# Causal masking of two attention branches: a GpSimd select on the probabilities in place of a VectorE add on the scores

### What is the reference?

```python
def causal_block_attention(q, k, v, log_decay=None):
    ...
    def attend(qb, qpos, kk, vv, kpos, qdec=None, kdec=None):
        s = jnp.einsum('bqhd,bkhd->bhqk', qb, kk, preferred_element_type=jnp.float32) * scale
        if qdec is not None:
            s = s + jnp.swapaxes(qdec, 1, 2)[..., :, None] - jnp.swapaxes(kdec, 1, 2)[..., None, :]
        s = jnp.where(kpos[None, :] <= qpos[:, None], s, -jnp.inf)
        p = jax.nn.softmax(s, axis=-1).astype(vv.dtype)
        return jnp.einsum('bhqk,bkhd->bqhd', p, vv)
    ...
```

### What was edited?

For FOX and MLA the mask of VectorE on the score tile goes away, and ScalarE waits for TensorE's scores alone. Behind the exponential, GpSimd runs an `affine_select` on the same at most 128 columns of `pt` that writes 0 where the key lies after the query, and the product waits for that. The select stands in GpSimd's list at the position of the "ST" step. SWA and the masks of the 16 first queries stay as they are.

```diff
--- before.py
+++ after.py
@@ -556,6 +556,7 @@
     extras_loaded = S("extra_rows_loaded")
     extras_placed = S("extra_rows_placed")
     query_doubled = S("query_doubled")
+    probs_masked = S("probs_masked")
     key_doubled = S("key_doubled")
     latent_high = S("latent_high_part")
     latent_ready = S("latent_ready")
@@ -920,6 +921,21 @@
                                 began["last"] = (pool_step.sem, pool_step.n)
                         settled()
                         pool.sem_inc(extras_placed.sem, extras_placed.tick((l, j)))
+                    elif s[0] == "ST":
+                        _, j, e, t, place = s
+                        br, p = JOBS[j]
+                        if br == SWA:
+                            continue
+                        k0, nk, q0, nq = key_tile(br, t)
+                        n = min(P * t + P - q0, nq)
+                        i = pt_slot(j, e, t)
+                        pool.wait_ge(probs_ready.sem, probs_ready.at(l, j, e, t))
+                        settled()
+                        nc.gpsimd.affine_select(out=pt[0:nk, i, 0:n], in_=pt[0:nk, i, 0:n], pattern=[[1, n]],
+                                                compare_op=ALU.is_ge, fill=0.0, base=q0 - P * t,
+                                                channel_multiplier=-1).then_inc(
+                            probs_masked.sem, probs_masked.tick((l, j, e, t)))
+                        began["last"] = (probs_masked.sem, probs_masked.n)
                     elif s[0] == "ones":
                         j = s[1]
                         pool.wait_ge(scores_ready.sem, scores_ready.at(l, j - 2, 1, 4))
@@ -1255,7 +1271,10 @@
                         br, p = JOBS[j]
                         k0, nk, q0, nq = key_tile(br, t)
                         i = pt_slot(j, e, t)
-                        act.wait_ge(scores_masked.sem, scores_masked.at(l, j, e, t))
+                        if br == SWA:
+                            act.wait_ge(scores_masked.sem, scores_masked.at(l, j, e, t))
+                        else:
+                            act.wait_ge(scores_ready.sem, scores_ready.at(l, j, e, t))
                         before = pt_before(j, e, t)
                         if before is not None:
                             act.wait_ge(product_done.sem, product_done.at(l, *before))
@@ -1575,7 +1594,10 @@
                                 pe.wait_ge(heads_copied.sem, heads_copied.at(l, j, 0))
                             elif j > 0:
                                 pe.wait_ge(heads_copied.sem, heads_copied.at(l, j - 1, 1))
-                        pe.wait_ge(probs_ready.sem, probs_ready.at(l, j, e, t))
+                        if br == SWA:
+                            pe.wait_ge(probs_ready.sem, probs_ready.at(l, j, e, t))
+                        else:
+                            pe.wait_ge(probs_masked.sem, probs_masked.at(l, j, e, t))
                         vals = vx[:, v % 2, t, e * HD:e * HD + P]
                         c = q0 - META
                         ins = nc.tensor.matmul(heads_out[:, c:c + nq], vals, pt[:, i, 0:nq], start=t == 0, stop=t == 4)
@@ -1968,11 +1990,9 @@
                         _, j, e, t, place = s
                         br, p = JOBS[j]
                         k0, nk, q0, nq = key_tile(br, t)
-                        if br == SWA:
-                            n, a = nq, CC_T0 if t == 0 else CC_BAND
-                        else:
-                            a = CC_TRI + q0 - P * t
-                            n = min(P * t + P - q0, nq)
+                        if br != SWA:
+                            continue
+                        n, a = nq, CC_T0 if t == 0 else CC_BAND
                         sc = banks[place["bank"]][0:nk, 0:n]
                         dve.wait_ge(scores_ready.sem, scores_ready.at(l, j, e, t))
                         nc.vector.tensor_tensor(sc, sc, cst[0:nk, a:a + n], ALU.add).then_inc(
```

### Where does the old version spend its time?

One profiled execution on the slowest core, in us unless ns is written; L12 is line 12 of the kernel. 1 busy time (PEld: TensorE's weight loads), 2 busy tenths in 40 slices (PEclk: granted clock), 3 DMA queues, 4 the chain that ended last, 5 costly groups with the idle time before them and its releaser, 6 DMA issues.

```text
span 1995.8 us, 36508 instructions
## 1 busy us (share of the span) xinstructions
PE 1924.6 (96%) x14436; PEld 1825.4 (91%) x14436; DVE 1156.3 (58%) x2121; ACT 764.1 (38%) x1466; POOL 1023.2 (51%) x1306
## 2 busy tenths in 40 slices
PE   7899999999999999999998999999999999999999
PEld 7889998888999999999998899988889999999887
DVE  7665576786564666552246654767865656566411
ACT  5465566555223222220134556666552232222100
POOL 7656454453354545544576564544534545545553
PEclk9999999999999999999999999999999999999999
DMA  4212211211232322333232121211111322322332
GB/s 148 75 45 64 64 54 43 63 45 54 64 119 85 104 87 85 96 94 97 86 107 75 43 65 58 60 43 64 45 52 64 129 88 93 96 95 88 103 95 95
DMA packets 44803, 156.32 MB, mean 78 GB/s; under 512 B 5012, under 2 KB 5268, under 8 KB 44504
## 3 DMA queue, kind: packets, MB, share of 16 engines
q1 hardware_dynamic: 44488, 153.75, 24.4%
q10 hardware_dynamic: 144, 0.22, 0.0%
HBM read 149.63 MB, written 4.26 MB: 77 GB/s over the span
## 4 chain that ended last, share of the span: by engine, by line
PE 79%; DVE 12%; ACT 5%; issue 3%; POOL 1%; DMA 0%; DVEq 0%; ACTq 0%; POOLq 0%
PE ps L1350 20%; PE ps L1353 20%; PE ps L1355 20%; PE ps L1581 5%; PE ps L1365 2%; PE ps L1361 2%; PE ps L1369 2%; PE ps L1364 2%; DVE rstd L1684 1%; PE ps L1494 1%; PE ps L1533 1%; DVE osum L1986 1%; DVE ps L1955 1%; PE ps L1539 1%; ACT square L1023 1%
## 5 line engine op out<-in xcount | busy, mean ns | idle before, releaser
L812 POOL TENSOR_TENSOR wl<-raw,wh 128x256 fp32r<-128x256 f32 x1076 | 796.1, 771 | 754.5 <-DVE wh L1663 747.2
L1350 PE MATMUL ps<-xh,wh 128*128 128x264 f32 (+1 forms) x2880 | 811.2, 303 | 16.8 <-DVE wl L1743 9.4
L1353 PE MATMUL ps<-xl,wh 128*128 128x264 f32 (+1 forms) x2880 | 764.1, 285 | 0.0
L1355 PE MATMUL ps<-xh,wl 128*128 128x264 f32 (+1 forms) x2880 | 584.7, 284 | 0.0
L1350 PEld LDWEIGHTS ps<-xh,wh 128*128 128x128 f32 x2880 | 547.0, 190 | 36.8 <-issue 22.3
L1353 PEld LDWEIGHTS ps<-xl,wh 128*128 128x128 f32 x2880 | 547.2, 190 | 17.1 <-issue 9.2
L1355 PEld LDWEIGHTS ps<-xh,wl 128*128 128x128 f32 x2880 | 451.1, 190 | 0.0
L1663 DVE CAST wh<-raw 128x1024 fp32r<-128x1024 f32 x270 | 202.1, 749 | 175.6 <-PE ps L1350 92.5
L1978 DVE TENSOR_TENSOR ps<-ps,cst 128x128 f32<-128x128 f32 (+6 forms) x240 | 75.2, 315 | 153.7 <-PE ps L1539 112.3
L1581 PE MATMUL ps<-pt,vx 128*128 128x512 f32 (+7 forms) x480 | 158.4, 410 | 2.7 <-ACT pt L1267 2.5
L1267 ACT ACTIVATE pt<-ps 128x256 f32<-128x256 f32 (+5 forms) x224 | 77.9, 363 | 102.7 <-DVE ps L1978 101.7
(11 more groups left out here) (192 smaller groups left out, 3407.7 us busy)
## 6 DMA issues: line engine op xcount, KB each, us to landing
raw<-weights SPq DMA_DIRECT2D x270, 512.0 KB, 3.5
h<-tokens SPq DMA_DIRECT2D x4, 528.0 KB, 6.9
h<-tokens SPq DMA_DIRECT2D x8, 264.0 KB, 4.9
residual<-h SPq DMA_DIRECT2D x8, 264.0 KB, 4.6
h<-residual SPq DMA_DIRECT2D x8, 264.0 KB, 5.6
out<-h SPq DMA_DIRECT2D x8, 256.0 KB, 4.4
cst<-constants SPq DMA_DIRECT2D x1, 1048.0 KB
extra<-positions SPq DMA_DIRECT2D x18, 4.1 KB
```

The lines of the kernel that those rows point to most:

```text
L812: ins = nc.gpsimd.tensor_tensor(wl[c % SPLIT][:, part], raw[:, c % RAW, part], wh[c % SPLIT][:, part].bitcast(F32), ALU.subtract)
L1350: a = nc.tensor.matmul(out, a_hi, x_hi[:, sl], start=first, stop=False)
L1353: nc.tensor.matmul(out, a_hi, x_lo[:, sl], start=False, stop=False)
L1355: ins = nc.tensor.matmul(out, a_lo, x_hi[:, sl], start=False, stop=last)
```

### How fast was the old version?

| | |
|---|---|
| median of 3 runs | 1996.79 us (1996.41 to 1997.28) |
| the profiled execution, own time | 1997.64 us |
| its span in the profile | 1995.8 us |
| TensorE matmuls (PE) busy | 1924.6 us, 96% |
| VectorE (DVE) busy | 1156.3 us, 58% |
| ScalarE (ACT) busy | 764.1 us, 38% |
| GpSimd (POOL) busy | 1023.2 us, 51% |
| chain that ended last | PE 79%, DVE 12%, ACT 5%, issue 3%, POOL 1% |
| granted TensorE clock, share of full speed | 0.993 |

### What did the forecast say?

TensorE was taken to bound the kernel. Waits of 16 us in FOX jobs and 8 us in MLA jobs, less 6 us from VectorE, gave +18 us, 2015 us, 8 times in 10 between 2000 and 2034.

### Faster or slower?

The edit cost 3.4% of the run time.

The changed kernel takes 2063.67 us (2061.27 to 2067.23) against 1996.69 us: ratio 1.0335, 95% interval 1.0323 to 1.0347. It is 67 us slower, more than three times the 18 us forecast and far above the range of 2000 to 2034 us.

A forecast was written before the change was run, and what follows sets the result against it.

The forecast's parts named there:

- The mechanism: GpSimd's program-order queue before the select: a weight-chunk split holds it 2.8 us; the select itself takes 0.2 to 0.4 us.
- the second FOX job as its sample: Second FOX job: tile 0's product could start near 121.9 instead of 119.78, about 2 us wait; tile 3's select just fits.
- The term of the waits: Products waiting for selects: 8 FOX jobs at about 2 us, 16 us; 8 MLA jobs at about 1 us, 8 us.
- The credit for VectorE: 160 of VectorE's 240 masks removed, about 48 us busy time; some 6 us credited through maxima and casts coming sooner.

### Why was the prediction wrong?

**The main cause.** The select that GpSimd now runs on the probabilities waits in GpSimd's list behind longer work, and TensorE waits for it: of the growth of the profiled span, 69.7 us, 43.1 us are idle time of TensorE and 26.6 us are matmuls that ran slower. Of 45.6 us that TensorE's products waited for selects, only 1.6 us fell on selects that found GpSimd free when their exponential ended; 69 of the 160 selects began over 1 us after it. For 42 of the 45.6 us the longest piece in front of the select was a weight split (four instructions, 2.8 us in all); row copies of 1.3 us and low parts of queries, keys and head outputs come next. With the splits alone put behind the selects, the waits fell to 16.0 us and the time from 2063.7 to 2016.0 us. With the splits and row copies cut to a few columns in place (and the rest of both left out), the waits fell to 14.5 us. The Trainium skill, page "PSUM — Partial Sum Buffer", section "Engine vs sequencer instructions", says that the queues of ScalarE, VectorE and GpSimd are strictly first in, first out; the traces agree, with a select that stood ready at the latest from 84.59 us and began at 88.79 us.

**The mechanism was foreseen.** The prediction said that the queue in front of the select costs, and not the select, estimated at 0.2 to 0.4 us; it measured 0.315 us on average. It took the second FOX job as its sample, with a wait of about 2 us at the first tile and none at the fourth. Measured there: 0.95 us in layer 1 and 2.2 us in layer 2 at the first tile, none at the fourth. But that job waited 3.2 and 4.5 us in all, since the second head, which the prediction did not read, waited 1.7 us at its last tile behind a split, and the first head 0.6 us at its last.

**The term of the waits was mis-sized.** This is the first step that failed. The sum put 16 us on the FOX jobs and 8 us on the MLA jobs. Measured were 26.1 and 19.5 us. Half of one job was read and taken for all eight; the first FOX job of each layer waits 4.4 to 4.6 us at one tile, the third 3.1 us. For MLA the prediction argued from the absence of row copies, without a row from an MLA stretch; there a product waits up to 2.8 us for a select that stands behind a split, and one such split took 4.2 us in place of 2.8.

**The clock was left out.** This is the second. The prediction priced each wait of TensorE at its own length and the matmuls behind it at nothing. Before the change the granted clock was 1.00 from 80 to 300 us, where the FOX jobs of layer 1 lie. In the changed kernel TensorE ran at the lower level behind a wait of 4.56 us in the first of these jobs: 17 matmuls in 5 us at a granted clock of 0.52, where 40 follow at 1.00. Over the kernel the same matmuls took 26.6 us longer, in keeping with a granted clock of 0.980 against 0.993. A kernel with a single select in each layer shows it by itself: two waits of 9.1 us in all made it 14.1 us slower, and its matmuls took 5.6 us longer. The Trainium skill, page "TensorE: Matmul & The Clock Gate", section "What's actually happening", describes half clock as the state that activity has to release; these runs agree, with 0.50 behind a single wait of 4.5 us.

**The credit for VectorE was not there.** This is the third, and the smallest. The prediction took off 6 us for 48 us of work that VectorE was rid of. With those masks left out and nothing in their place the kernel took 1995.6 us against 1997.0 us, ratio 0.9994 (0.9985 to 1.0004). In the kernel before, VectorE stood idle for 109 us at these masks, waiting for TensorE's scores, so the masks were already hidden.

**The sum in its sizes.** 45.6 us of waits for the select, less some 2.5 us by which TensorE's other idle time fell, and 26.6 us of slower matmuls make 69.7 us, the growth of the span.

**Is it the place behind the exponential?** In part, by another way. With VectorE doing the same step behind the exponential the kernel took 2032.8 us; with that step one position later in VectorE's list, 2009.9 us. In the first of the two VectorE held up row maxima that TensorE needed: TensorE's waits other than those in front of the products were 78 us, against 64 us in the kernel before and 61 us with the later step. A mask on the scores waits for TensorE alone; that this is why it was cheap where it stood is likely, but no run shows it by itself. Why some 13 us stay with the later step is open.

### What carries over to other kernels?

Before a step with a deadline goes to an idle-looking engine, put its place in that engine's list beside the instructions that stand just ahead of it there, job by job and tile by tile: here, on an engine busy 51% of the time with pieces of 2.8 us, 69 of 160 short steps began over 1 us late. Price a wait of TensorE of several microseconds above its own length: here 43 us of added idle time, with single waits up to 4.6 us, brought 27 us of slower matmuls. With the splits put behind the selects, where the waits for selects were 2.2 us at most, 16 us of added idle time brought 6.6 us. And give no credit without a run for work taken off an engine that stands waiting for the bottleneck anyway: here 160 masks less on VectorE were worth nothing that could be told from zero.

### What did the runs show of the hardware that was not expected?

Behind single waits of TensorE of 2.8 to 4.6 us the granted clock was low over the next 5 us, in which TensorE was busy. In the changed kernel it was 0.50 behind waits of 4.56 and 3.14 us, and 0.69 and 0.66 behind waits of 4.44 and 2.84 us; behind the longest of them it was back at 1.00 in the next stretch. So waits of one length did not cost the same. A two-operand instruction of VectorE on 128x528 (`rstd<-square,rstd`) took 946 ns in the changed kernel and 791 ns with GpSimd's splits shortened; the instruction itself was the same. That VectorE and GpSimd hinder each other is one reading, but no run here tried it by itself, and another two-operand instruction of VectorE (`al<-cv,ah`) took 702 ns in the one kernel and 701 ns in the other.
